# A Conformer/SSD block on eight cores: conv operand loaded in the last SSD slot, statistics between evacuations, gate SiLU ahead of the norm, output LayerNorm chains in PSUM

### What does this kernel compute?

```python
h = layer_norm(x, ln_emb_g, ln_emb_b)                      # (4, 4096, 1024)
proj = einsum('bld,de->ble', h, w_in)
xs, z, bm, cm, dt_raw, glu, cgate = split(proj)
...                                                        # SSD branch: conv 4, chunked scan, gate, RMSNorm -> y_ssm
glu = glu + b_glu
u = glu[..., :1024] * sigmoid(glu[..., 1024:])
u = causal_depthwise_conv(u, conf_conv_w, conf_conv_b)     # width 31
u = silu(layer_norm(u, conf_ln_g, conf_ln_b))
y_conf = u * silu(cgate)
out = einsum('ble,ed->bld', concat([y_ssm, y_conf]), w_out) + b_out
h = layer_norm(2 ** 0.25 * h + out, ln1_g, ln1_b)          # "l1" below
gate = sigmoid(einsum('bld,de->ble', h, w_ple_gate))
ple = einsum('blq,qd->bld', p, w_ple_proj)
h = layer_norm(2 ** 0.25 * h + gate * ple, ln2_g, ln2_b)   # "l2" below
```

### What does the change do?

In the SSD phase SP loads the conv operand of quarter 0 itself: the first half behind the U store of group 4, the second half behind that of group 7 and ahead of the last two YS stores. The operand's buffer becomes one of the SSD's two buffers of conv output, which lives on into the Conformer phase (`g.xq`, `g.ut`).

In the Conformer phase SP loads CB first, with a semaphore of its own, and CG and CL behind the first U store; POOL loads Wcg once the first conv group is done, and makes the product of round n ahead of β of n+1. DVE reads the first half of the statistics between the evacuations 4 to 7, then the second half, and makes all four aggregates in a row, with Newton steps of three operations; in quarter 3 it copies the transposed product in place of ACT. ACT makes `silu_g(n, 0)`, `silu_n(n-1)`, `silu_g(n, 1)`, `norm(n)`, in this order.

In the output phase `chain` keeps the variance and one copy of the factor in PSUM (bank 3 for l1, bank 7 for l2). It has 12 operations where it had 9, and none of them reads two tensors of SBUF, or reads and writes only SBUF. PE waits for the chain before it writes those banks again.

```diff
@@ phase_ssd, sp
+        def load_u(h):
+            e.wait_ge(yd, 24)
+            for j in range(2):
+                e.wait_ge(u_st[j], 32 * (h + 1))
+            e.wait_ge(uh_st[h], 64)
+            for f in range(4):
+                e.dma_start(out=g.ut[f * 32:(f + 1) * 32, 16 * h:16 * h + 16, :],
+                            in_=g.U_d[f, h * 512:(h + 1) * 512, 0:136].rearrange("(b c) t -> c b t", c=32)).then_inc(g.ut_ld[h], 16)
...
                         store_u(i)
+                        if i == 4:
+                            load_u(0)
...
+        load_u(1)
         store_ys(30)
         store_ys(31)
...
-        e.wait_ge(uh_st, 16 * 8)
@@ phase_conf, sp
-        load_u(0, 0)
-        load_u(0, 1)
-        for t_, d_ in ((CB, g.cbbc_d), (CG, g.cgbc_d), (CL, g.clbc_d)):
-            e.dma_start(out=t_[:, :], in_=d_[:, :]).then_inc(bc_ld, 16)
+        e.dma_start(out=CB[:, :], in_=g.cbbc_d[:, :]).then_inc(cb_ld, 16)
         for q in range(3):
             for i in range(4):
                 store_u(q + 1, i)
+                if q == 0 and i == 0:
+                    for t_, d_ in ((CG, g.cgbc_d), (CL, g.clbc_d)):
+                        e.dma_start(out=t_[:, :], in_=d_[:, :]).then_inc(bc_ld, 16)
@@ phase_conf, pool
+        e.wait_ge(cv, 1)
         for j in range(2):
             e.dma_start(out=Wcg[:, :, j * 512:(j + 1) * 512],
...
-        e.wait_ge(bc_ld, 48)
+        e.wait_ge(bc_ld, 32)
...
-                if psi < 3:
-                    beta(n + 1)
                 e.wait_ge(ns_ok, n + 1)
                 e.wait_ge(g_ok, 2 * n + 2)
                 e.tensor_tensor(out=gy[n % 2][:, :], in0=gy[n % 2][:, :], in1=nn[n % 2][:, :], op=ALU.mult).then_inc(y_ok, 1)
+                if psi < 3:
+                    beta(n + 1)
@@ phase_conf, dve
+        def half_stats(q, psi, c):
+            e.wait_ge(cv_ok, 8 * q + 4 * c + 4)
             if q > 0:
                 e.wait_ge(rs_ok, q)
+            tkd.mark(e.bn_stats(out=bst[psi][:, c, :], in_=cvo[:, 3 - psi, c * 512:(c + 1) * 512]))
+
+        def conv_stats(q, gI):
+            conv_ev(q, gI)
+            if gI >= 4:
+                half_stats(q, gI - 4, 0)
+
+        def stats(q):
             for psi in range(4):
...
+                half_stats(q, psi, 1)
+            tkd.wait(e)
+            for psi in range(4):
+                tkd.mark(e.bn_aggr(out=mv[:, psi, :], in_=bst[psi][:, :, :]))
             tkd.wait(e)
...
-            tkd.mark(newton(e, tkd, ve, lr, tb, 4))
+            tkd.mark(newton_stt(e, tkd, ve, lr, tb, 4))
...
-                    e.wait_ge(bc_ld, 48)
-                conv_ev(0, gI)
+                    e.wait_ge(cb_ld, 16)
+                conv_stats(0, gI)
...
+                gam(n)
+                if q == 3 and i > 0:
+                    e.wait_ge(yT, n)
+                    e.tensor_copy(out=tokens(q, i - 1), in_=g.psb(7)[:, :].rearrange("p (a b) -> p a b", a=8)).then_inc(yc_ok, 1)
@@ phase_conf, act
-            norm(4 * q)
             for i in range(4):
                 n = 4 * q + i
                 if q < 3:
                     sig_b(q + 1, 4 + i)
                 silu_g(n, 0)
-                silu_n(n)
+                if i > 0:
+                    silu_n(n - 1)
                 silu_g(n, 1)
-                if i < 3:
-                    norm(n + 1)
-                if i > 0:
+                norm(n)
+                if i > 0 and q < 3:
                     yc_ev(n - 1)
-        yc_ev(15)
+            silu_n(4 * q + 3)
@@ phase_out, dve
+        def chain(s, t, normed, done, bank):
+            y, n, mv = s["r"][t % 2][:, :], s["n"][t % 2], s["mv"][t % 2]
+            ve, yp = (g.PS[bank][:, 2 * j:2 * j + 2] for j in range(2))
+            tb = s["tb"][:, :]
             if t >= 2:
                 e.wait_ge(normed, 2 * (t - 1))
...
+            tkd.mark(e.tensor_scalar_add(out=ve, in0=mv[:, :, 1], scalar1=LN_EPS))
+            tkd.wait(e)
+            tkd.mark(seed_rsqrt(e, ve, y, 2))
+            for it in range(2):
+                tkd.wait(e)
+                tkd.mark(e.tensor_copy(out=yp, in_=y))
+                tkd.wait(e)
+                tkd.mark(e.tensor_tensor(out=tb, in0=y, in1=yp, op=ALU.mult))
...
+            tkd.mark(e.tensor_copy(out=y, in_=yp))
+            e.scalar_tensor_tensor(out=n[:, :], in0=mv[:, :, 0], scalar=-1.0, in1=yp, op0=ALU.mult, op1=ALU.mult).then_inc(done, 1)
@@ phase_out, pe
+            if m % 2 == 0:
+                e.wait_ge(rs1, m // 2 + 1)
...
+                if nb == 1 and m % 2 == 0:
+                    e.wait_ge(rs2, m // 2)
```

More of the change, by code:

```diff
@@ L134, in phase_ssd @@
     hal = [sb(nc, st, f"hal{j}", [128, 12, 3], BF16) for j in range(2)]
-    x_c = [sb(nc, st, f"x_c{j}", [128, 12, 512], BF16) for j in range(2)]
+    x_c = [sb(nc, st, "x_c0", [128, 12, 512], BF16), g.xq]
     gzb = sb(nc, st, "gz", [128, 6, 1024], BF16)
@@ L257, in store_u @@
             e.wait_ge(uh_ok, i + 1)
-            e.dma_start(out=g.U_d[:, i * 128:(i + 1) * 128, 0:8].rearrange("f c t -> c f t"), in_=uh[:, i, :, :]).then_inc(uh_st, 16)
+            e.dma_start(out=g.U_d[:, i * 128:(i + 1) * 128, 0:8].rearrange("f c t -> c f t"), in_=uh[:, i, :, :]).then_inc(uh_st[i // 4], 16)
+        def load_u(h):
[6 more added lines that the diff above has]
+                            in_=g.U_d[f, h * 512:(h + 1) * 512, 0:136].rearrange("(b c) t -> c b t", c=32)).then_inc(g.ut_ld[h], 16)
         for i in range(4):
@@ L1417, in phase_conf @@
     bga, bgb = g.bga, g.bgb
-    bst = [sb(nc, st, f"bstB{j}", [128, 2, 6], F32) for j in range(2)]
+    bst = [sb(nc, st, f"bstB{j}", [128, 2, 6], F32) for j in range(4)]
     mv = sb(nc, st, "mvB", [128, 4, 2], F32)
@@ L1447, in load_u @@
         def load_u(qq, h):
-            if qq > 0:
-                for j in range(2):
-                    e.wait_ge(u_st[j], 16 * (4 * (qq - 1) + 2 * h + 2))
-                e.wait_ge(cv, 8 * (qq - 1) + 4 * h + 4)
+            for j in range(2):
+                e.wait_ge(u_st[j], 16 * (4 * (qq - 1) + 2 * h + 2))
+            e.wait_ge(cv, 8 * (qq - 1) + 4 * h + 4)
             for f in range(4):
@@ L1528, in conv_ev @@
                             op=ALU.add).then_inc(cv_ok, 1)
-        def stats(q):
-            e.wait_ge(cv_ok, 8 * (q + 1))
+        def half_stats(q, psi, c):
+            e.wait_ge(cv_ok, 8 * q + 4 * c + 4)
             if q > 0:
                 e.wait_ge(rs_ok, q)
-            for psi in range(4):
-                sp_ = 3 - psi
-                if psi >= 2:
-                    tkd.wait(e)
-                for c in range(2):
-                    tkd.mark(e.bn_stats(out=bst[psi % 2][:, c, :], in_=cvo[:, sp_, c * 512:(c + 1) * 512]))
-                tkd.wait(e)
-                tkd.mark(e.bn_aggr(out=mv[:, psi, :], in_=bst[psi % 2][:, :, :]))
+            tkd.mark(e.bn_stats(out=bst[psi][:, c, :], in_=cvo[:, 3 - psi, c * 512:(c + 1) * 512]))
[4 more added lines that the diff above has]
+        def stats(q):
+            for psi in range(4):
+                half_stats(q, psi, 1)
+            tkd.wait(e)
+            for psi in range(4):
+                tkd.mark(e.bn_aggr(out=mv[:, psi, :], in_=bst[psi][:, :, :]))
             tkd.wait(e)
@@ L1587, in dve @@
                     glu(q + 1, 4 + i)
-                if i < 3:
-                    gam(n + 1)
+                if n == 0:
+                    e.wait_ge(bc_ld, 32)
+                gam(n)
+                if q == 3 and i > 0:
+                    e.wait_ge(yT, n)
+                    e.tensor_copy(out=tokens(q, i - 1), in_=g.psb(7)[:, :].rearrange("p (a b) -> p a b", a=8)).then_inc(yc_ok, 1)
+        e.wait_ge(yT, 16)
+        e.tensor_copy(out=tokens(3, 3), in_=g.psb(7)[:, :].rearrange("p (a b) -> p a b", a=8)).then_inc(yc_ok, 1)
     def act(e):
@@ L1749, in lnset @@
     def lnset(n):
-        return {"mv": [sb(nc, st, f"{n}mv{j}", [128, 2, 2], F32) for j in range(2)], "ve": sb(nc, st, n + "ve", [128, 2], F32),
+        return {"mv": [sb(nc, st, f"{n}mv{j}", [128, 2, 2], F32) for j in range(2)],
                 "tb": sb(nc, st, n + "tb", [128, 2], F32),
@@ L1947, in dve @@
                 stats1(b)
-                chain(l1, t, n1_ok, rs1)
+                chain(l1, t, n1_ok, rs1, 3)
             if t >= 1:
@@ L1956, in dve @@
                 r2b(q)
-                chain(l2, t - 1, o_ok, rs2)
+                chain(l2, t - 1, o_ok, rs2, 7)
             if t == NP - 1:
```

29 lines of the change are left out of this document (13 added, 16 removed).

### What does the profiler show before the change?

One profiled execution on the slowest core, in us unless ns is written; L12 is line 12 of the kernel. 1 busy time (PEld: TensorE's weight loads), 2 busy tenths in 40 slices (PEclk: granted clock), 3 DMA queues, 4 the chain that ended last, 5 costly groups with the idle time before them and its releaser, 6 DMA issues. The chain is left out here.

```text
span 1256.9 us, 19999 instructions; the slowest of 8 cores (1232.7 to 1256.9 us)
## 1 busy us (share of the span) xinstructions
...
## 2 busy tenths in 40 slices
...
GB/s 216 138 140 113 69 34 12 0 5 2 17 5 19 19 4 18 33 90 65 32 91 100 27 34 33 18 36 31 104 54 69 241 136 84 84 84 51 34 34 67
DMA packets 98446, 76.80 MB, mean 61 GB/s; under 512 B 60518, under 2 KB 87398, under 8 KB 98344
## 3 DMA queue, kind: packets, MB, share of 16 engines
...
...
## 5 line engine op out<-in xcount | busy, mean ns | idle before, releaser
L1060 PE MATMUL bank<-hT_s,W_s 128*128 128x512 bf16 x512 | 132.6, 406 | 35.3 <-DVE raw_s L507 25.0
L1485 POOL TENSOR_TENSOR nn_s<-nn_s,CL_s 128x1024 f32<-128x1024 f32 x16 | 37.7, 2355 | 233.1 <-DVE nn_s L1556 233.1
L1073 PE MATMUL bank<-raw_s,diag_s 128*128 128x512 bf16 x352 | 95.0, 394 | 27.6 <-ACT x_c_s L857 14.9
L507 DVE CAST raw_s<-bank 128x512 bf16<-128x512 f32 x88 | 61.4, 697 | 80.6 <-PE bank L1060 80.6
L857 ACT ACTIVATE x_c_s<-bank,c4b_s 128x512 bf16<-128x512 f32 x78 | 53.7, 689 | 129.3 <-PE bank L1073 129.1
L1684 PE MATMUL bank<-Wcg_s,hT_s 128*128 128x512 bf16 x256 | 68.9, 418 | 40.9 <-ACT gy_s L1611 40.9
L1649 PE MATMUL bank<-hT_s,W_s 128*128 128x512 bf16 x384 | 93.6, 394 | 6.4 <-PEq L92 6.4
L1670 PE MATMUL bank<-W_s,ut_s 128*128 128x128 bf16 x1024 | 72.8, 234 | 29.6 <-DMA ut_s<-U_dram 17.2
L1060 PEld LDWEIGHTS bank<-hT_s,W_s 128*128 128x128 bf16 x512 | 49.3, 102 | 101.7 <-issue 57.9
L1670 PEld LDWEIGHTS bank<-W_s,ut_s 128*128 128x128 bf16 x1024 | 68.0, 106 | 32.9 <-issue 31.0
L2035 PE MATMUL bank<-W_s,hT_s 128*128 128x512 bf16 x256 | 71.5, 430 | 6.8 <-PEq L92 3.6
...
## 6 DMA issues: line engine op xcount, KB each, us to landing
...
YS_dram<-xn_s SPq DMA_DIRECT2D x16, 256.0 KB, 2.8
W_s<-w_in POOLq DMA_DIRECT2D x4, 1024.0 KB, 13.3
...
```

The source lines that it names most:

```text
L507: e.tensor_copy(out=raw[n % 3][:, 3:515], in_=g.PS[0][:, :]).then_inc(raw_ok, 1)
L1060: ins = e.matmul(g.PS[0][:, :], lhsT=w, rhs=g.hT[:, q % 4, k, :], start=(k == 0), stop=(k == 7))
L1073: ins = e.matmul(g.PS[1][:, :], lhsT=diag4[:, m, k, :], rhs=raw[n % 3][:, k:k + 512], start=(k == 0), stop=(k == 3))
```

### How fast was the old version?

| | |
|---|---|
| runs shown | median 1255.94 us, 1254.38 to 1257.09 |
| profiled execution | 1258.43 us, span 1256.9 (core 7, the slowest; the cores 1232.7 to 1256.9) |
| granted TensorE clock, core 7 | 0.899 of full speed in the mean |
| busy share of the span | PE 76%, DVE 58%, POOL 40%, ACT 38% |
| phases on core 7 | SSD to 645.0, Conformer to 962.4, output to 1253.5 |

### What did the forecast say?

PE's matmuls bound the kernel, or, at PE's holes, the releasing engine's queue. 5 − 18.5 − 7 − 11.5 − 6 − 16 = −54 took 1258.4 to 1204.4 profiled; less 2.5, rounded up: 1203, range 1188 to 1232.

### What happened to the run time?

Change in run time: -4.0%.

The changed kernel takes 1204.84 us in the median (1202.07 at the lowest) against 1255.94 for the kernel before on the same chip: the ratio is 0.960, with a 95% interval of 0.955 to 0.965. The prediction was 1203 in a range of 1188 to 1232.

The account below looks back on a forecast made before the run.

Parts of the forecast that it names:

- Barrier, +5: After the SSD phase: last YS stores wait behind the operand load on SP, so the barrier opens 5 us later.
- Opening, −18.5: Conformer phase start: operand already there, DVE's work sets the pace; 41.5 us rather than 60.0, −14 to −20.
- Periods, −3.5 each: Quarters 0 to 2, between ends of last conv groups (C): 67 us against 70.4, for each of two periods.
- the loop: Gate rounds: hand-overs from y_T(n) to y_T(n+2) take 16.8 us, 8.4 per round, where PE has 7.36 of work.
- cold piece: Periods of quarters 0 to 2: a slow stretch of PE matmuls takes each from 66.3 to 67 us.
- Quarter 2 to 3, −11.5: Operand's second half issued ahead of w_out's loads, PE's 9.41 us wait goes; 57.8 against 69.35, −8 to −14.
- Last stretch, −6 within −4 to −7.5: Last conv group to output phase: first hole goes, rounds of 7.1, DVE copies 0.7; about 41 us against 47.2.
- Output phase, −16 within −8 to −18: Chain operations run free beside POOL at 0.30 each; l2 chain 3.3 to 3.6 for 8.4, iteration 27.1 for 30.9.
- A: Rival, output phase: chain operations writing PSUM from SBUF are held up too; +10 rather than −16, total 1229; chance 0.1.
- C: Rival, gate rounds: PE reaches 7.5 per round; periods 62.5, quarter 3 54, total 1188; chance 0.13.
- B: Rival, gate rounds: sixteen holes of 1 to 3 us cool PE, 1.7 each, +27, gain halved, 1230; chance 0.12.
- D: Rival, Conformer and output phases: small holes keep PE at half clock, mean about 0.77, eating the whole 54; chance 0.04.

Follow-up runs that it names:

- out_only: The kernel before with only the new output-phase chain and PE's two waits; 1232.02 and 1243.47 us, ratio 0.985.
- conf_load: The changed kernel with quarter 0's operand loaded at the Conformer phase's start, CG, CL and gate weights still late; 1200.46 us, ratio 0.957.
- best: The changed kernel with in_place's gate rounds and conf_load's operand load at the Conformer phase's start; 1185.42 us, ratio 0.943.
- act_old: The changed kernel with ACT's and POOL's gate-round order, gamma's place on DVE and ACT's quarter 3 copies put back; 1216.82 us, ratio 0.970.
- yc_contig: The changed kernel with DVE's quarter 3 copies written to consecutive elements of a free buffer, output incomplete; 1202.10 us, ratio 0.958.
- in_place: The changed kernel with norm to SiLU in place on the conv's tile, γ ahead of the GLU, all copies on DVE; 1188.97 us, ratio 0.946.

### Why the prediction came out as it did

The sum was right to a microsecond in the mean span (−53.3 for −54), and that is partly luck: the two periods and the last stretch fell short by 4.4 together, and the output phase gave 4.4 more. Two parts of the change also got credit that the runs don't give them: the operand's move into the SSD phase, and the new order of the gate rounds outside quarter 2 to 3.

- **Barrier, +5: right.** Over all traces here the barrier is at 640.8 with the YS stores straight behind the U store (before, out_only, conf_load, best) and at 646.3 with the operand between them (eight kernels).
- **Opening, −18.5: right in size (−17.4) and in what sets it now.** DVE's weights pace it, with three waits for the GLU (1.94, 2.93 and 1.26 on core 2). Which load had held it was put down to DVE's wait for the constants; the runs show that these wait behind the operand, and the operand for loads beside it.
- **Periods, −3.5 each: the loop was right, the term mis-sized (−2.2, −2.7).** The first transpose came at C+16.4 (16.9 forecast), and the spacing is 8.1 to 8.9 where no slow piece lies between, up to 10 where one does. The step that was mis-sized is the "cold piece", 0.7 in the forecast (66.3 to 67). On most cores a period has one stretch of slow pieces, behind the first or the fourth transpose's hole, and it costs 1.6; cores 2 and 7 have both from C0 to C1 and take 69.4 and 69.3, the others 67.6 to 67.9. The forecast also let the removed hole and the shorter statistics share the gain; act_old shows that the statistics make all of it.
- **Quarter 2 to 3, −11.5: right (−12.0).** Some 3.6 of this should be the statistics', as in the two other periods; act_old, which has them, is at 66.3, but its cores range from 60.0 to 70.2. The rest is the lead of the operand over w_out, of which 3 us do as well.
- **Last stretch, −6 within −4 to −7.5: missed (−3.7).** The step that failed is "copies to the token buffer are on idle DVE (0.7 rather than 2.4)". They take 2.42 to 2.49, like ACT's. I took the price from a copy of the same shape with another destination pattern, while ACT's copy into this very destination was in the trace; yc_contig gives 1.5 us of the missing 2.3 back. The rounds are also longer than the 7.1 forecast: on core 2 the four of them take 31.7 from the first norm to the end of the last product, 7.9 each. And what did come is not the order's: act_old, with the old order and ACT's copies, has 43.6, so 3.3 of the 3.7 are the statistics.
- **Output phase, −16 within −8 to −18: the mechanism right, the term mis-sized (−20.4).** An operation of the chain takes 0.26 from start to start, not 0.30. So the chain is 2.85, l1's grew by 0.5 instead of 1, the hole ahead of ple is 1.47 instead of 1.9, and the iteration 26.7 instead of 27.1. In the mean over the cores, from l2 chain to l2 chain, the five iterations whose chain POOL held gave 20.9 (forecast 4.7 and 14.8); the next grew by 0.4 and not 1.0, and what follows by 1.3 and not 2.5.

Of the rivals, A (writes into PSUM held up) fell: 0.16 for each. C (the loop doesn't bind) fell for this kernel, and in_place shows what it would have been worth. B showed behind some of the holes of 2 us and more, but not behind those of 1, so the gain wasn't halved; D's clock rose instead of falling (0.92 and 0.90 for 0.85 and 0.87).
